# Letting the first expert gathers start at once, and naming the first half between query tiles

## The diff under test

The wait of GpSimd for the weight tile is removed. TensorE names the first half in quarters after the fifth and sixth tiles of query 1, in other PSUM banks, and no longer after the second scores; ScalarE copies these names ahead of query 1. VectorE does the look-up of half 0 and the first dot before the second choice instead of after it; four more dots of half 0 go ahead of the look-up of half 1 than did.

```diff
-NAMED_BANKS = (4, 7, 5, 6)
+NAMED_BANKS = ((4, 7, 6, 4), (4, 7, 5, 6))
...
-                wait_landed(pool, FIRST["query1"] + 5)
                 for g in range(2):
                     for k in range(TOPK):
                         if k % HALF == 0:
...
-                def project(name, lhs, groups, bank):
+                def project(name, lhs, groups, bank, between=None):
...
                         last.then_inc(tile_used, 1)
+                        if between is not None:
+                            between(i)
...
                     pe.wait_ge(idx_ready, 2 * g + i // 2 + 1)
-                    if g == 1:
-                        pe.wait_ge(names_copied, i + 1)
+                    if g == 0 and i == 3:
+                        pe.wait_ge(names_copied, 1)
...
+                def names_of_first(i):
+
+                    if i in (4, 5):
+                        for quarter in (2 * (i - 4), 2 * (i - 4) + 1):
+                            name_quarter(0, quarter)
+
                 pe.wait_ge(xn2T_ready, 1)
                 for g in range(2):
-                    project(f"query{g}", lambda k, h: xn2T[:, k % 4, k // 4 * OWN:(k // 4 + 1) * OWN], NH, 4 + g)
+                    project(f"query{g}", lambda k, h: xn2T[:, k % 4, k // 4 * OWN:(k // 4 + 1) * OWN], NH, 4 + g,
+                            between=(None, names_of_first)[g])
...
                     pe.wait_ge(qT_ready, g + 2)
+                    if g == 1:
+                        pe.wait_ge(names_copied, 3)
...
+                pe.wait_ge(names_copied, 4)
                 pe.wait_ge(s_copied, 2)
-                for g in range(2):
-                    for i in range(4):
-                        name_quarter(g, i)
+                for i in range(4):
+                    name_quarter(1, i)
...
-                    if g == 1:
-                        copy_names(0)
                     act.wait_ge(soft_in, g + 1)
                     nc.scalar.activation(gate[:, g, :], gate[:, g, :], ACT.Exp).then_inc(soft_out, 1)
+                    if g == 0:
+                        copy_names(0)
                 copy_names(1)
...
+                find_shares(0)
+                dve.wait_ge(rep_done, 1)
+                dot(0, 0)
                 query_turned(1)
                 choose(1)
-                dve.wait_ge(rep_done, 1)
-                dot(0, 0)
-                find_shares(0)
-                dot(0, 1)
-                dot(0, 2)
+                for k in range(1, 6):
+                    dot(0, k)
                 find_shares(1)
-                for k in range(3, 12):
+                for k in range(6, 12):
                     dot(0, k)
```

More of the change, by code:

```diff
@@ L459, in name_quarter @@
                     pe.wait_ge(idx_ready, 2 * g + i // 2 + 1)
-                    if g == 1:
-                        pe.wait_ge(names_copied, i + 1)
+                    if g == 0 and i == 3:
+                        pe.wait_ge(names_copied, 1)
                     for k in range(4):
-                        last = nc.tensor.matmul(ps[:, NAMED_BANKS[i], k * P:(k + 1) * P],
+                        last = nc.tensor.matmul(ps[:, NAMED_BANKS[g][i], k * P:(k + 1) * P],
                                                 idx_f[:, g, 4 * i + k:4 * i + k + 1].broadcast_to([P, P]), ident,
@@ L610, in copy_names @@
                         act.wait_ge(idx_named, 4 * g + i + 1)
-                        nc.scalar.activation(named[g][:, i * BLOCK:(i + 1) * BLOCK], ps[:, NAMED_BANKS[i], :], ACT.Copy)\
+                        nc.scalar.activation(named[g][:, i * BLOCK:(i + 1) * BLOCK], ps[:, NAMED_BANKS[g][i], :], ACT.Copy)\
                             .then_inc(names_copied, 1)
```

## What the kernel has to compute

```python
def peer_ffn(xn, w_query, sub_keys_1, sub_keys_2, expert_u, expert_v):
    q = (xf @ w_query).reshape(t, PEER_HEADS, D_KEY)          # 8 heads, 2 x 128 wide
    s1 = jnp.einsum('thd,nd->thn', q1, sub_keys_1)
    s2 = jnp.einsum('thd,nd->thn', q2, sub_keys_2)
    v1, i1 = lax.top_k(s1, PEER_TOPK)                         # 16 of 128, twice
    v2, i2 = lax.top_k(s2, PEER_TOPK)
    cand = (v1[..., :, None] + v2[..., None, :]).reshape(t, PEER_HEADS, PEER_TOPK * PEER_TOPK)
    sc, ci = lax.top_k(cand, PEER_TOPK)                       # 16 of 256 pairs
    idx = ...                                                 # 16 experts per token and head
    gate = jax.nn.softmax(sc, axis=-1)
    u = jnp.take(expert_u, ib, axis=0)
    act = jax.nn.gelu(jnp.einsum('td,thkd->thk', xb, u), approximate=False)
    vv = jnp.take(expert_v, ib, axis=0)
    return jnp.einsum('thk,thkd->td', gb * act, vv)
```

## Baseline

| what | value |
|---|---|
| time, median of 3 runs | 474.52 us (473.62 to 475.22) |
| the profiled execution | 474.56 us; span 473.0 us on core 1, the slowest |
| spans of cores 0 to 7 | 468.3, 473.0, 464.5, 471.6, 465.3, 471.1, 471.6, 465.6 us |
| read from HBM | 161.80 MB, 343 GB/s over the span |
| busy share | PE 61%, DVE 30%, POOL 14%, ACT 11% |
| DMA engines by slice of 1/40 span | 8999999999999999999999999999979999999991 |

### Profiler output for the unedited kernel

One profiled execution on the slowest core, in us unless ns is written; L12 is line 12 of the kernel. 1 busy time (PEld: TensorE's weight loads), 2 busy tenths in 40 slices (PEclk: granted clock), 3 DMA queues, 4 the chain that ended last, 5 costly groups with the idle time before them and its releaser, 6 DMA issues.

```text
span 473.0 us, 4702 instructions; the slowest of 8 cores (464.5 to 473.0 us)
## 1 busy us (share of the span) xinstructions
PE 288.7 (61%) x1710; PEld 119.6 (25%) x1710; DVE 143.1 (30%) x293; ACT 51.1 (11%) x88; POOL 67.2 (14%) x75
## 2 busy tenths in 40 slices
PE   0599879988966645756656643163301495675673
PEld 0386245322822212101022321162100130011101
DVE  0324111000400000000020160078999999900001
ACT  2411210000001000200000010022550100010000
POOL 2100000000000000000000007400133334475000
PEclk9999778878865555555557565576565565679766
DMA  8999999999999999999999999999979999999991
GB/s 212 335 334 339 343 335 342 346 330 338 332 344 334 350 344 333 342 333 339 336 346 348 338 326 297 323 344 340 342 220 321 342 341 336 341 329 319 335 329 46
DMA packets 22637, 152.57 MB, mean 323 GB/s; under 512 B 3712, under 2 KB 3968, under 8 KB 4100
## 3 DMA queue, kind: packets, MB, share of 16 engines
q1 hardware_dynamic: 13104, 94.51, 59.1%
q0 software_dynamic: 9216, 57.32, 36.0%
q10 hardware_dynamic: 296, 0.45, 0.4%
HBM read 161.80 MB, written 0.26 MB: 343 GB/s over the span
## 4 chain that ended last, share of the span: by engine, by line
DMA 30%; SPq 23%; issue 16%; DVE 13%; PE 11%; another core or an unknown queue 4%; ACT 1%; DVEq 1%; POOL 1%; POOLq 0%; ACTq 0%
SPq L251 23%; DMA ring<-weights 22%; DMA ring<-expert_v,v_idx 6%; DVE xnT L870 4%; PE ps L346 3%; PE ps L528 3%; DMA x_nat<-x_window 2%; DVE x_nat L878 2%; PE ps L313 2%; PE ps L336 1%; PE ps L478 1%; POOL ring L294 1%; DVE x_nat L805 0%; DVE x_nat L817 0%
## 5 line engine op out<-in xcount | busy, mean ns | idle before, releaser
L313 PE MATMUL ps<-ring,xnT 128*32 128x256 f32 (+1 forms) x512 | 72.5, 578 | 24.6 <-DMA ring<-weights 24.6
L870 DVE SCALAR_TENSOR_TENSOR xnT<-ring,ps 128x2048 f32<-128x2048 f32 x32 | 71.1, 2283 | 0.2 <-DVE x_nat L861 0.2
L528 PE MATMUL ps<-ring,x_nat 128*32 128x512 f32 x256 | 47.1, 809 | 23.5 <-DMA ring<-expert_v,v_idx 19.7
L285 POOL DMA_INDIRECT ring<-expert_u,idx x32 | 30.2, 943 | 217.4 <-issue 161.9
L313 PEld LDWEIGHTS ps<-ring,xnT 128*32 128x32 f32 (+1 forms) x512 | 25.5, 144 | 71.2 <-issue 68.3
L439 PE MATMUL ps<-ring,mixT 128*32 128x512 f32 x128 | 31.0, 1058 | 18.2 <-DMA ring<-weights 17.4
L294 POOL DMA_INDIRECT ring<-expert_v,v_idx x32 | 31.7, 990 | 32.4 <-DVE xnT L870 22.4
L313 PE MATMUL ps<-ring,work 128*32 128x256 f32 x256 | 23.2, 511 | 13.2 <-DMA ring<-weights 13.2
L528 PEld LDWEIGHTS ps<-ring,x_nat 128*32 128x32 f32 x256 | 8.6, 125 | 61.5 <-issue 61.3
L508 PE MATMUL ps<-work,rows 128*128 128x512 f32 x8 | 6.2, 954 | 20.4 <-DVE x_nat L914 20.4
L313 PEld LDWEIGHTS ps<-ring,work 128*32 128x32 f32 x256 | 9.6, 136 | 27.0 <-issue 25.0
(11 more groups left out here) (214 smaller groups left out, 255.3 us busy)
## 6 DMA issues: line engine op xcount, KB each, us to landing
ring<-weights SPq DMA_DIRECT2D x88, 1024.0 KB, 33.8
x_nat<-x_window SPq DMA_DIRECT2D x2, 1024.0 KB, 9.7
ring<-expert_u,idx POOLq DMA_INDIRECT x32, 19.8
ring<-expert_v,v_idx POOLq DMA_INDIRECT x32, 18.0
smalls<-small ACTq DMA_DIRECT2D x1, 297.5 KB, 8.7
out<-work SPq DMA_DIRECT2D x1, 128.0 KB, 1.8
out<-work ACTq DMA_DIRECT2D x1, 128.0 KB, 1.8
sxT<-gains ACTq DMA_DIRECT2D x1, 18.0 KB
```

Source lines behind the costliest of these rows:

```text
L285: pool.indirect_dma_start(ring[:, slot(n), :], None, expert_u, bass.IndirectOffsetOnAxis(ap=idx[:, g, k:k + 1], axis=0))\
L313: last = nc.tensor.matmul(ps[g * rows_of:(g + 1) * rows_of, bank, 0:width], lhs(k, g), w[:, kk * 1024 + g * width:kk * 1024 + (g + 1) * wi ...
L528: last = nc.tensor.matmul(ps[b * OWN:(b + 1) * OWN, 4, :], spread[:, g, k, :], v[:, b * BLOCK:(b + 1) * BLOCK], start=False, stop=g == 1 a ...
L870: nc.vector.scalar_tensor_tensor(out=products[k % 2], in0=u, scalar=1.0, in1=x_rep, op0=ALU.mult, op1=ALU.mult, accum_out=dots[:, g, k:k + ...
```

## Forecast, written ahead of the run

Bound by traffic, time lost only where DMA runs dry: core 1 gains 0.9 + 1.0 + 3.1 = 5.0 us, core 6 2.9 us, then sets the end, so 4 us or so. Predicted 470.5 us, 8 in 10 between 467 and 474.

## Measured

The kernel now needs 0.88% less time.

The changed kernel took 470.65 us, median of 4 runs (470.45 to 470.74), beside 474.48 us (473.62 to 475.22) for the kernel before: a ratio of 0.9912, 95% interval 0.9887 to 0.9937. Timed again elsewhere beside the kernel before, it gave 0.9956 (0.9937 to 0.9976) and 0.9956 (0.9936 to 0.9975). So the change makes the kernel faster by 2 to 4 us. Absolute times shift with the chip (the kernel before took 474.5, 478.9, 472.3 and 472.3 us in four sets of runs), so runs of different sets are compared by their ratios.

The account below looks back on a forecast made before the run.

Parts of the forecast that it names:

- The bound and the main cause: Whole kernel: 161.80 MB at 343 GB/s fill the span; without GpSimd's wait, gathers start 6 us earlier and fill the first gap.
- The second hole: Core 1, 344 to 350 us: 3.1 us of idle DMA, closed by VectorE's earlier look-up and dots.
- What the slowest core gains: Core 6, idle 2.9 us at 284 to 291 us, ends near 468.7 us and sets the time: 4 us or so.
- The other side: Before half 1: gathers delay the second choice some 10 us, idle DMA grows 3 us, about 477 us; slower by over 0.3%: 0.08.
- Engines that finish early gain nothing: All engines: one done sooner gains nothing by itself; only where DMA engines run dry counts; no size given.

## Afterwards

### Why the prediction was right in its time and half wrong in its sum

**The bound and the main cause: right.** The forecast said that traffic bounds the kernel and that time is lost only where a core's DMA engines run dry, in two holes: one at 277 to 291 us, before the first gathers, and one at 340 to 356 us, before the gathers of the second half of the heads. The main cause of the gain is that GpSimd no longer waits for a weight tile before its first gather. In the kernel before, the first gather began 6.1 us after its indices (277.65 to 283.70 us on core 1), the queued weights ran out in the meantime (their share of the DMA engines was 99% from 277 to 281 us, 71% to 284, 30% to 286 and 6% to 288 us), and the DMA engines of the eight cores were idle for 0.3 to 4.8 us between 277 and 291 us, 2.1 us on average (16.9 / 8). With that wait alone taken away the kernel took 469.84 us, the whole change 470.09 us and the kernel before 472.29 us in the same runs. With the wait put back into the changed kernel the gain was gone: 478.93 us beside 478.86 us for the kernel before.

The Trainium skill, "HBM Reference", Specifications, gives about 358 GB/s for a core when both cores of a pair stream. The trace agrees: core 1 of the changed kernel moved 315 to 348 GB/s in windows of 6 us and more with DMA shares of 0.98 to 1.01, and 346 GB/s over the span of its slowest core is close to that figure.

**The second hole: the term that was sized wrong.** The sum for core 1, the slowest, was 0.9 + 1.0 + 3.1 = 5.0 us, and 3.1 us of it came from idle DMA engines at 344 to 350 us, to be closed by VectorE's earlier look-up of shared experts and its earlier dots, which free slots for gathers. They do close it: core 1's DMA share in that window went from 0.49 to 0.98, and with only VectorE's old order put back cores 0 to 3 were idle again for 2.2 to 5.6 us at 340 to 356 us. But it is not a fixed cost. With VectorE's old order it opened by 1.1 us or more only on cores whose second choice (of the experts for the second half of the heads) had its first indices at 313.6 us or later. In the runs that timed both kernels together it was at most 0.6 us wide with the wait alone gone, and there the reordering was worth nothing that can be measured (469.84 against 470.09 us). The step that failed was to book the 3.1 us of one profiled execution to the reordering. Core 1's mean span fell in those runs by 4.3 us with the wait alone gone and by 4.2 us with the whole change (470.1 to 465.8 and 465.9 us), so the reordering had no part in it. Why the wait alone was enough there is open, since no trace of the kernel before was taken on that chip.

**What the slowest core gains: a size that was right partly by luck.** The forecast had core 6 set the end after the change, 2.9 us earlier than before, the width of its hole, and came to a gain of 4 us or so. In the first set of runs the gain was 3.8 us; in the profiled executions core 6 ended 4.2 us earlier, and core 5 was the last, at 468.5 us, where 468.7 us had been forecast for core 6. In the two later sets it was 2.2 to 2.4 us, because core 1 gained 3.6 and 4.2 us, but cores 5 and 6, which set the end in 16 of 21 executions, gained only 1.5 and 1.9 us (core 5) and 0.9 us (core 6) in their mean spans. So it is right that another core takes over, and the 2.9 us for it are three times what the later sets measured for core 6.

A possible reason can be read from the trace of the kernel before. When a core ran dry, its neighbour ran faster. Cores 2 and 3 from 284 to 291 us:

```profile
284.00:291.00 7.00, 3.81 (x32) 1.28 (x32) 0.00 (x0) 0.00 (x0) 5.17 (x7) 0.50 0.95 383
284.00:291.00 7.00, 5.69 (x48) 2.05 (x48) 1.05 (x6) 0.48 (x2) 4.73 (x5) 0.50 0.61 200
```

Core 7 moved 386 GB/s beside core 6 with its 207 GB/s in the same window, and in the changed kernel all four moved 322 to 346 GB/s. At the end it goes the other way: from 454 to 458 us core 3 of the kernel before moved 418 GB/s while core 2, done early, moved 23. So a hole costs a pair of cores less than its width: an estimate for cores 6 and 7 from these rates is 7 us x (2 x 339 - 593) / 339 = 1.8 us of one core's traffic, for 2.9 us of idle time (339 GB/s is what both moved from 20 to 270 us). The forecast counted the whole 2.9 us. How much of the shortfall this explains was not tested.

That the first chip gained more because its second hole was open more often is possible and was not tested either; the kernel with the wait alone gone was not timed there.

**The other side: its delay came, its cost did not.** The strongest case against the change was that gathers crowd out the last query tiles, so that the second choice comes some 10 us later and the second hole grows by 3 us. The gathers do take bandwidth: from 278 to 292 us on core 1 of the changed kernel they (q0) had 55.5% of the engines' time and the weights (q1) 43.7%.

```profile
q0 software_dynamic: 351, 2.63, 55.5%
q1 hardware_dynamic: 294, 2.09, 43.7%
```

On core 1 the last query tile was used at 291.4 us instead of 287.8 us. On cores 4 to 7 the second choice came 16.6 to 19.0 us later than before (317.3 to 319.9 us, where it had been 300.4 to 301.1 us), more than the 10 us feared. Yet these cores were idle for 0.3 us at most at 340 to 356 us: 16 MB of gathers had been issued before it, and the first gather of the second half now follows its indices by 1.0 us instead of 9.4 us. On core 5 the products that lay out the names of the chosen experts, one at a time, held TensorE until 298 us and the last two query tiles behind them; then VectorE did the look-up and the first dot before it took up query 1 at 309.5 us, which TensorE had ready at 303 us. So part of this delay is made by the reordering itself.

The Trainium skill, "DMA: Bandwidth & Descriptors", Queues, rings and completion order, says that each engine takes turns between its queues by packets. The packet counts above, 351 and 294, are within a fifth of each other and fit that; that the turns are taken by packet, no run here shows.

**Engines that finish early gain nothing: not contradicted, but VectorE had less to spare than assumed.** The forecast said that an engine that is done sooner gains nothing by itself. The reverse was tested by computing dots of the second half twice in the changed kernel. With two doubled dots (4.6 us more on VectorE) the time rose by 0.8 us, from 469.89 to 470.65 us. With four (9.1 us more) the ratio to the kernel before was 1.008, from one run, where the changed kernel has 0.991 to 0.996, and the slowest core's DMA engines were idle for 7.6 us at 400 to 440 us. Cores whose expert_v indices of half 0 stood at 365.9 us or earlier were idle for 0.4 us at most under the same load. The slack of VectorE, estimated as the added work less the idle time that it brought, was 1.5 to 5.1 us on the cores that ran dry (9.1 - 7.6 and 9.1 - 4.0 us; with two dots 4.6 - 2.8 = 1.8 us on the slowest) and about 9 us or more on the four others of that execution. My expectation that four doubled dots are free everywhere was wrong.

### What to carry to other kernels

In a kernel bound by traffic, look for the slices in which the DMA engines are idle, ask for each what the next transfer was waiting for, and take that wait away: one line here, worth 1.6 and 2.5 us where it was taken out alone, while a rearrangement of three engines beside it added nothing measurable in the runs that timed both together. Count such holes on every core, and in more than one execution, before summing them: a hole that depends on how late a choice comes opens on some cores in some runs. What the slowest core loses is not yet what the time gains: ask by how much the next slowest cores gain, and whether a neighbour ran faster during the hole. Before spending an engine's idle time, check on its latest core how long the transfers already issued will last.

### What was not expected of the hardware

In some traces other engines started ready work late while GpSimd issued gathers. ScalarE of the kernel before copied the second query 10.2 us after TensorE's last product ended (289.03 to 299.22 us) on core 1, but within 0.2 us on core 5, where GpSimd issued gathers just the same (timeline of ScalarE, core 1 and then core 5):

```profile
299.22 0.38 ACT L630 ACTIVATE q_sb<-ps 128x256 f32<-128x256 f32 x1 [15.39 <-remote]
```

```profile
289.90 0.39 ACT L630 ACTIVATE q_sb<-ps 128x256 f32<-128x256 f32 x1 [6.60 <-PE ps L313]
```

In the changed kernel on core 5 the small naming products of TensorE came one at a time, with idle time before each that nothing in the profile explains:

```profile
293.12 0.37 PE L464 MATMUL ps<-ident,x_nat 128*128 128x128 f32 x1 [1.09 <-issue]
294.57 0.37 PE L464 MATMUL ps<-ident,x_nat 128*128 128x128 f32 x1 [1.08 <-issue]
296.03 0.37 PE L464 MATMUL ps<-ident,x_nat 128*128 128x128 f32 x1 [1.08 <-issue]
```

These stalls lie on the way to the second choice and differ from core to core and run to run. Their cause was not tested and stays open.
